# Up projection fed with x g, token scale multiplied in afterwards by GpSimd; first cache pages and first down weights moved

**Profile.** The page is one execution under the profiler, slowest core; times in us unless marked ns, Lnnn a source line. Parts: engine busy times, 40 slices in busy tenths (PEclk is TensorE's granted clock), DMA queues, the critical chain, the costliest instruction groups (busy, mean ns, idle before and its releaser), DMA issues.

```text
span 607.2 us, 11817 instructions
## 1 busy us (share of the span) xinstructions
PE 561.3 (92%) x4490; PEld 484.7 (80%) x4490; DVE 405.7 (67%) x838; ACT 256.6 (42%) x553; POOL 62.3 (10%) x160
## 2 busy tenths in 40 slices
PE   5899989899999999889998997999999999799993
PEld 4899978675675765647576896999999999799993
DVE  4662466488795786967549776577888877844433
ACT  4552342343141330422380162566776576534321
POOL 1000001712111121110100000011111111100000
PEclk9999999999999899998999997999999999899997
DMA  8479994889999999999990254045654454373502
GB/s 293 138 256 370 372 315 145 270 299 345 379 382 383 379 386 379 381 384 384 388 325 11 96 168 152 1 139 174 200 180 138 138 181 148 84 224 118 175 1 78
DMA packets 107834, 142.08 MB, mean 234 GB/s; under 512 B 13181, under 2 KB 70665, under 8 KB 107788
## 3 DMA queue, kind: packets, MB, share of 16 engines
q1 hardware_dynamic: 60124, 91.41, 43.0%
q10 hardware_dynamic: 46896, 47.71, 24.0%
q0 software_dynamic: 768, 2.36, 1.2%
HBM read 137.50 MB, written 6.32 MB: 237 GB/s over the span
## 4 chain that ended last, share of the span: by engine, by line
PE 65%; DMA 12%; SPq 9%; DVE 6%; issue 3%; ACT 3%; DVEq 0%
DMA wbuf<-in_w_in 9%; PE ps L649 9%; PE ps L613 9%; PE ps L651 8%; PE ps L650 8%; SPq L474 5%; PE ps L969 4%; PE ps L971 4%; PE ps L970 4%; PE ps L788 4%; DMA arena_k<-in_cache_diff_k 3%; SPq L465 2%; PE ps L824 2%; SPq L457 2%; DVE arena_k L1339 2%
## 5 line engine op out<-in xcount | busy, mean ns | idle before, releaser
L649 PE MATMUL ps<-xhi,whi 128*128 128x288 f32 x328 | 97.1, 296 | 0.0
L650 PE MATMUL ps<-xlo,whi 128*128 128x288 f32 x328 | 96.8, 295 | 0.0
L651 PE MATMUL ps<-xhi,wlo 128*128 128x288 f32 x328 | 96.4, 294 | 0.0
L1339 DVE STREAM_TRANSPOSE arena_k<-arena_k 128x1024 f32<-128x1024 f32 x64 | 75.9, 1221 | 12.4 <-DMA arena_k<-in_cache_diff_k 12.4
L613 PE MATMUL ps<-hT,wbuf 128*128 128x288 f32 x256 | 67.5, 418 | 0.0
L651 PEld LDWEIGHTS ps<-xhi,wlo 128*128 128x128 f32 x328 | 61.8, 188 | 0.0
L650 PEld LDWEIGHTS ps<-xlo,whi 128*128 128x128 f32 x328 | 61.5, 188 | 0.0
L649 PEld LDWEIGHTS ps<-xhi,whi 128*128 128x128 f32 x328 | 61.4, 187 | 0.0
L613 PEld LDWEIGHTS ps<-hT,wbuf 128*128 128x128 f32 x256 | 48.4, 194 | 14.1 <-issue 1.8
L969 PE MATMUL ps<-fhi,dhi 128*128 128x288 f32 x176 | 53.2, 302 | 4.0 <-issue 4.0
L649 PE MATMUL ps<-xhi,phi 128*128 128x288 f32 x168 | 50.1, 298 | 3.1 <-DVE plo L1344 2.8
(11 more groups left out here) (254 smaller groups left out, 1193.7 us busy)
## 6 DMA issues: line engine op xcount, KB each, us to landing
arena_k<-in_cache_moba_k SPq DMA_DIRECT2D x64, 256.0 KB, 7.2
arena_k<-in_cache_diff_k SPq DMA_DIRECT2D x64, 256.0 KB, 8.4
wbuf<-in_w_up ACTq DMA_DIRECT2D x16, 1024.0 KB, 6.5
arena_v<-in_cache_moba_v SPq DMA_DIRECT2D x56, 256.0 KB, 8.7
arena_v<-in_cache_diff_v SPq DMA_DIRECT2D x56, 256.0 KB, 10.4
wbuf<-in_w_down ACTq DMA_DIRECT2D x8, 1408.0 KB, 6.4
wbuf<-in_w_in ACTq DMA_DIRECT2D x8, 1024.0 KB, 14.6
wbuf<-in_w_gate ACTq DMA_DIRECT2D x8, 1024.0 KB, 13.0
```

The lines of the kernel that those rows point to most:

```text
L649: mm(ps[:, q, 0:TOK], high[:, k, :], xhi[:, k, :], start=(k == 0), stop=False)
L650: mm(ps[:, q, 0:TOK], high[:, k, :], xlo[:, k, :], start=False, stop=False)
L651: last = mm(ps[:, q, 0:TOK], low[:, k, :], xhi[:, k, :], start=False, stop=(k == DT - 1))
L1339: v.transpose(keys[:, g, :], keys[:, g, :]).then_inc(k_turned, 1)
```

**Old kernel.**

- time, median of 3 runs: 610.79 us (607.61 to 612.14)
- profiled execution: time, span: 609.01 us, 607.2 us
- TensorE, VectorE, ScalarE, GpSimd busy: 92%, 67%, 42%, 10%
- input projection (17 to 102 us): TensorE mostly busy, DMA at 368 to 372 GB/s from 45 to 75 us
- second normalisation (368.0 to 375.3 us): TensorE busy 2.77 us of 7.30
- up projection, 375.3 to 410.0 us: granted clock 0.95
- up projection, 410 to 450 us: TensorE busy throughout, VectorE 32.82 us, ScalarE 27.56, GpSimd 5.07; granted clock 1.00
- up to down, 518.0 to 522.0 us: TensorE busy 0.27 us of 4.00
- down projection, 522 to 560 us: granted clock 0.96

**Computes.**

```python
def rmsnorm(x, g):
    xf = x.astype(F32)
    y = xf * lax.rsqrt(jnp.mean(xf * xf, axis=-1, keepdims=True) + EPS)
    return (y * g.astype(F32)).astype(x.dtype)

def conv_ffn(h, prev, w_up, conv_w, conv_b, w_down):
    L = h.shape[1]
    u = h @ w_up
    ext = jnp.concatenate([prev.astype(u.dtype), u], axis=1)
    c = conv_b
    for i in range(CONV_W):                       # CONV_W = 3
        c = c + conv_w[i] * ext[:, i:i + L]
    gate, val = jnp.split(c, 2, axis=-1)
    return (jax.nn.silu(gate) * val) @ w_down, ext[:, L:]

def layer_forward(x, conv_prev, attend, nrm_a, w_in_l, w_gate_l, w_oa, w_ob, w_o, nrm_f, w_up_l, cw, cb, w_dn):
    h = rmsnorm(x, nrm_a)
    qa, ka, va, qd, kd, vd = project(h, w_in_l)   # 3072 columns
    oa, ob = attend(qa, ka, va, qd, kd, vd)       # sampled tokens attend to 8 pages of 128 cached rows each
    x = x + merge(h, oa, ob, w_gate_l, w_oa, w_ob, w_o)
    f, conv_new = conv_ffn(rmsnorm(x, nrm_f), conv_prev, w_up_l, cw, cb, w_dn)
    return x + f, ...                             # then a last rmsnorm; d_model 1024, d_ff 2816
```

**Patch.** Three parts. On SyncE's queue, the values of the first sampled sequence are asked for as soon as the norm vectors are turned (`set_pe`), its keys as soon as x is turned, and the store of the bias lines comes behind them. The up projection multiplies x g (`uhi`, `ulo`), made tile by tile as the residual tiles are added; the token scale is computed between its first matmuls, copied by ScalarE to `rr`, and GpSimd multiplies it into the copied rows `ext` in place (`scale_up`), before ScalarE applies the first tap; GpSimd's low part of the gated product (`lower_ff`) takes its place between those. Of the down weights, the high parts of the first three pieces are made one tile earlier in the last chunk, and the first two low parts within its convolution. Some buffers move.

```diff
@@ -183,11 +183,11 @@
         xhi = nc.alloc_sbuf_tensor_at("xhi", [P, DT, TOK], F32R, offset=at_s)
         xlo = nc.alloc_sbuf_tensor_at("xlo", [P, DT, TOK], F32R, offset=at_s + 4 * DT * TOK)
         fhis = [nc.alloc_sbuf_tensor_at(f"fhi{n}", [P, m, TOK], F32R, offset=at)
-                for n, (at, m) in enumerate(((at_h, 8), (at_o, 8), (at_k, 6)))]
+                for n, (at, m) in enumerate(((at_h, 8), (at_s, 8), (at_k, 6)))]
         flo = nc.alloc_sbuf_tensor_at("flo", [P, FT, TOK], F32R, offset=at_q)
         dhi = nc.alloc_sbuf_tensor_at("dhi", [P, 3, 11, P], F32R, offset=at_v)
         dlos = [nc.alloc_sbuf_tensor_at(f"dlo{n}", [P, 11, P], F32R, offset=at)
-                for n, at in enumerate((at_v + 4 * 4224, at_v + 4 * 5632, at_s + 4 * 4608))]
+                for n, at in enumerate((at_v + 4 * 4224, at_v + 4 * 5632, at_o))]
         at_b = nc.sbuf_base
         bias_s = sb("bias_s", [P, 2, NPG, 32])
         ownS = sb("ownS", [P, DB, 2, NEW])
@@ -205,6 +205,8 @@
         ohi = nc.alloc_sbuf_tensor_at("ohi", [P, 4, DT, P], F32R, offset=at_s)
         mhi = nc.alloc_sbuf_tensor_at("mhi", [P, DT, TOK], F32R, offset=at_k + 4 * 5888)
         mlo = nc.alloc_sbuf_tensor_at("mlo", [P, DT, TOK], F32R, offset=at_k)
+        uhi = nc.alloc_sbuf_tensor_at("uhi", [P, DT, TOK], F32R, offset=at_o)
+        ulo = nc.alloc_sbuf_tensor_at("ulo", [P, DT, TOK], F32R, offset=at_b)
         drr = nc.alloc_sbuf_tensor_at("drr", [P, 4, TOK], F32, offset=at_b)
 
         ident = con[:, C_ID:C_ID + P]
@@ -262,7 +264,7 @@
         nsum, nrr = small[:, 32:35], small[:, 36:39]
         diag2 = arena_q[:, 4608:4992].rearrange("p (t n) -> p t n", n=P)
         up0 = arena_q[:, 0:4096].rearrange("p (h k n) -> p h k n", h=2, k=8)
-        ynat = arena_s[:, 0:3072].rearrange("p (t n) -> p t n", n=D)
+        ynat = arena_s[:, 3328:6400].rearrange("p (t n) -> p t n", n=D)
         dsq = arena_s[:, 4096:4096 + 4 * TOK].rearrange("p (m t) -> p m t", t=TOK)
         ztmp = arena_s[:, 5248:5248 + 2 * TOK].rearrange("p (s t) -> p s t", s=2)
         neglam, dgain = small[:, 0:1], small[:, 1:2]
@@ -329,6 +331,7 @@
             sem(n) for n in ("y_made", "y_turned", "y_copied", "y_squared", "y_summed", "y_meaned", "y_rooted", "y_scaled"))
         y_root_set, y_stored = sem("y_root_set"), sem("y_stored")
         y_added = sem("y_added")
+        rr_set, ext_scaled = sem("rr_set"), sem("ext_scaled")
         y_out = [sem(f"y_out{n}") for n in range(3)]
 
 
@@ -444,10 +447,6 @@
             sp.dma_start(pages[:, :], a["page_table"].rearrange("(o b) g -> o (b g)", o=1)).then_inc(pt_in, 16)
 
 
-            sp.wait_ge(set_up, 5)
-            sp.dma_start(gonce[:, :], Gsb).then_inc(g_out, 16)
-            sp.wait_ge(g_out, 16)
-            sp.dma_start(gdram[:, :, :], gonce[:, :].unsqueeze(1).broadcast_to([HEADS, P, GW])).then_inc(g_out, 16)
             g = gdram[:, :, :]
 
             def page(name, pg):
@@ -481,12 +480,17 @@
 
             sp.wait_ge(pt_in, 16)
             ids = page_ids(0)
-            sp.wait_ge(tile_ready, 4)
+            sp.wait_ge(set_pe, 1)
             for kind in range(2):
                 v_pages(0, kind, range(NPG), ids)
-            sp.wait_ge(tile_ready, 8)
+            sp.wait_ge(x_turned, DT)
+            sp.wait_ge(diag_set, 3)
             for half in range(2):
                 load_k(0, half, ids)
+            sp.wait_ge(set_up, 5)
+            sp.dma_start(gonce[:, :], Gsb).then_inc(g_out, 16)
+            sp.wait_ge(g_out, 16)
+            sp.dma_start(gdram[:, :, :], gonce[:, :].unsqueeze(1).broadcast_to([HEADS, P, GW])).then_inc(g_out, 16)
             for s, (h0, h1) in enumerate(((0, 8), (8, HEADS))):
                 sp.wait_ge(g_out, 32)
                 sp.wait_ge(tile_ready, 20 + 4 * s)
@@ -592,11 +596,28 @@
                     queries(b + 1)
                 shuffle(b)
 
-            for c in range(11):
+            def scale_up(c, q):
+
+                pool.wait_ge(ext_ready, c * 8 + 2 * q + 2)
+                e = ext[:, 4 * (c % 2) + q, :]
+                nc.gpsimd.tensor_tensor(e[:, 2:258], e[:, 2:258], rr[:, 0:SEQ], ALU.mult).then_inc(ext_scaled, 1)
+                new = e[:, 258:306].rearrange("p (b r) -> p b r", r=6)[:, :, 2:6]
+                nc.gpsimd.tensor_tensor(new, new, rr[:, SEQ:TOK].rearrange("p (b t) -> p b t", t=T), ALU.mult
+                                        ).then_inc(ext_scaled, 1)
+
+            def lower_ff(c):
                 pool.wait_ge(f_high, c + 1)
                 high = fhis[c // 4][:, 2 * (c % 4):2 * (c % 4) + 2, :]
                 nc.gpsimd.tensor_tensor(flo[:, 2 * c:2 * c + 2, :], ffT[:, 2 * c:2 * c + 2, :], high.bitcast(F32),
                                         ALU.subtract).then_inc(f_split, 1)
+
+            pool.wait_ge(rr_set, 1)
+            for c in range(11):
+                for q in range(4):
+                    scale_up(c, q)
+                    if q == 2 and c >= 1:
+                        lower_ff(c - 1)
+            lower_ff(10)
             pool.wait_ge(stored, 16 * 6)
             pool.wait_ge(y_stored, 16 * 3)
             pool.wait_ge(conv_out, 16 * 8)
@@ -642,13 +663,13 @@
                     last = turn_x(j, n)
                 last.then_inc(x_turned, 1)
 
-            def split_tile(q, high, low):
+            def split_tile(q, high, low, mhigh=xhi, mlow=xlo):
 
 
                 for k in range(DT):
-                    mm(ps[:, q, 0:TOK], high[:, k, :], xhi[:, k, :], start=(k == 0), stop=False)
-                    mm(ps[:, q, 0:TOK], high[:, k, :], xlo[:, k, :], start=False, stop=False)
-                    last = mm(ps[:, q, 0:TOK], low[:, k, :], xhi[:, k, :], start=False, stop=(k == DT - 1))
+                    mm(ps[:, q, 0:TOK], high[:, k, :], mhigh[:, k, :], start=(k == 0), stop=False)
+                    mm(ps[:, q, 0:TOK], high[:, k, :], mlow[:, k, :], start=False, stop=False)
+                    last = mm(ps[:, q, 0:TOK], low[:, k, :], mhigh[:, k, :], start=False, stop=(k == DT - 1))
                 return last
 
 
@@ -916,32 +937,34 @@
                 for k in range(DT):
                     last = out_part(m, k)
                 last.then_inc(tile_ready, 1)
-            token_sums(hT[:, 0, :], squares_added, summed)
-            pe.wait_ge(diag2_set, 3)
-            for n, (t0, cnt) in enumerate(TOKENS):
-                last = mm(ps[:, 7, t0:t0 + cnt], ones[0:cnt, :], diag2[0:cnt, n, 0:cnt], start=True, stop=True)
-            last.then_inc(rr_spread, 1)
 
             def up(c):
                 for q in range(4):
                     if not first(c):
                         pe.wait_ge(ext_ready, c * 8 + 2 * (q - 3))
                     pe.wait_ge(w_split, c * 4 + q + 1)
-                    split_tile(q, whi[:, q], wlo[:, q]).then_inc(tile_ready, 1)
-
-            pe.wait_ge(mix_taken, 24)
+                    split_tile(q, whi[:, q], wlo[:, q], uhi, ulo).then_inc(tile_ready, 1)
+
+            pe.wait_ge(mix_taken, 23)
             for k in range(DT):
                 pe.wait_ge(x_split, DT + k + 1)
                 for q in range(3):
                     if k == 0:
                         pe.wait_ge(w_split, q + 1)
-                    mm(ps[:, q, 0:TOK], whi[:, q, k, :], xhi[:, k, :], start=(k == 0), stop=False)
-                    mm(ps[:, q, 0:TOK], whi[:, q, k, :], xlo[:, k, :], start=False, stop=False)
-                    last = mm(ps[:, q, 0:TOK], wlo[:, q, k, :], xhi[:, k, :], start=False, stop=(k == DT - 1))
+                    mm(ps[:, q, 0:TOK], whi[:, q, k, :], uhi[:, k, :], start=(k == 0), stop=False)
+                    mm(ps[:, q, 0:TOK], whi[:, q, k, :], ulo[:, k, :], start=False, stop=False)
+                    last = mm(ps[:, q, 0:TOK], wlo[:, q, k, :], uhi[:, k, :], start=False, stop=(k == DT - 1))
                     if k == DT - 1:
                         last.then_inc(tile_ready, 1)
+                if k == 2:
+                    token_sums(hT[:, 0, :], squares_added, summed)
+                if k == 5:
+                    pe.wait_ge(diag2_set, 3)
+                    for n, (t0, cnt) in enumerate(TOKENS):
+                        last = mm(ps[:, 7, t0:t0 + cnt], ones[0:cnt, :], diag2[0:cnt, n, 0:cnt], start=True, stop=True)
+                    last.then_inc(rr_spread, 1)
             pe.wait_ge(w_split, 4)
-            split_tile(3, whi[:, 3], wlo[:, 3]).then_inc(tile_ready, 1)
+            split_tile(3, whi[:, 3], wlo[:, 3], uhi, ulo).then_inc(tile_ready, 1)
             with pe.Fori(1, 11) as i:
                 up(i)
 
@@ -1166,11 +1189,11 @@
                     upper_part(0, 0, j - 3)
                 act.wait_ge(mix_taken, 16 + j + 1)
                 fn(hT[:, j, :], xT[:, j, :], ACT.Square).then_inc(squared, 1)
+                fn(uhi[:, j, :], xT[:, j, :], ACT.Identity, scale=gcol[:, j, 1:2]).then_inc(x_high, 1)
             act.wait_ge(meaned, 2)
             fn(nrr, nsum, ACT.Sqrt).then_inc(rooted, 1)
-            for j in range(DT):
```

(42 more changed lines are left out.)

**Predicted.** TensorE was taken to set the pace where the change acts. Normalisation 6.5, down weights 5 and pages 2, less 2 for GpSimd in the chain, gave 11.5 us: 599 us, range 591 to 607.

**After the run.** The edit cost 2.4% of the run time.

| | before | changed |
|---|---|---|
| time, median | 611.25 us (607.61 to 612.14) | 624.17 us (622.07 to 629.17) |
| ratio | | 1.024, 95% interval 1.0176 to 1.0304 |
| profiled execution: time, span | 609.01, 607.2 us | 629.17, 627.4 us |
| TensorE, VectorE, ScalarE, GpSimd busy | 92%, 67%, 42%, 10% | 91%, 67%, 42%, 22% |
| first up matmul to first down matmul | 375.3 to 521.7 us: 146.4 | 369.7 to 540.5 us: 170.9 |

The changed kernel is slower by 2.4%.

What follows compares the result with a forecast made beforehand.

Steps and rivals of the forecast that it cites:

- the price of GpSimd's multiplications: Up projection: products of 256 and 32 elements take 1.3 us with two handovers, mostly hidden by ScalarE; 2 us taken off.
- The rival that was named: Up projection: GpSimd and VectorE slow each other, 2 us more per 12.8 us chunk, 22 us in all: 619 us; slower 0.06.
- The earlier pages: Input projection: pages moved into the queue's free stretch relieve the later weights, 2 us, perhaps 3, passed on by attention.
- The down weights: Ahead of the down projection: first low weights made two tiles earlier remove the idle time, 4 us, plus about 1 us clock.
- The normalisation: Ahead of the up projection: TensorE goes straight on with x g, 5 us, plus 1.5 us of clock: 6.5 us.
- The part of these sums put down to the clock: Behind the two gaps: granted clock of 0.95 and 0.96 recovers, 1.5 us in the up and about 1 us in the down projection.

**Why the prediction was wrong.**

The forecast was a faster kernel, 599 us, from gains of 13.5 us and a loss of 2 us; the kernel came out slower, 624.17 us against 611.25.

**The step that failed is the price of GpSimd's multiplications.** They were put at 1.3 us per tile with the handovers, mostly hidden behind ScalarE's next high weights, and 2 us in all were taken off. They cost 32 us: without the two products, and so without the token scale, the same kernel takes 592.13 us. The size of a product alone was judged right (0.65 and 0.25 us where nothing blocks it). What was left out is that a GpSimd product and a VectorE instruction that both read two operands from SBUF exclude each other. In the profile a product of 32 elements takes 0.25 us free and 1.23 us where VectorE's 1.2 us of low weights run, ending 0.1 us behind them; those in turn stretch to 1.67 or 1.75 us where a product runs first. The Trainium skill, page "SBUF — State Buffer", section "Who interferes with whom", states that a DVE (VectorE) instruction with two SBUF inputs contends with a GpSimd instruction that reads SBUF and not with one that only writes it. The Trainium skill, same page, section "SBUF: two separate sides", states that whichever of the two starts first keeps the shared ports for its whole instruction and the other blocks fully. The trace agrees with both: the stretched instructions above are those that start second, and memsets in place of the products left the low weights at 1.216 us and the kernel at 592.99 us.

**Why so much came of it.** ScalarE and VectorE feed each other in a loop: ScalarE hands VectorE the first tap of every tile, and its silu of a chunk waits for VectorE's last tap. This loop had next to no room. In the kernel before, VectorE takes up the first taps of two successive chunks 12.60 us apart (450.92 and 463.52 us):

```profile
450.92 0.54 DVE L1682 SCALAR_TENSOR_TENSOR arena_k<-arena_k,vnat 128x304 f32<-128x304 f32 x1 [1.01 <-ACT arena_k L1205]
...
455.17 1.52 DVE L1682 SCALAR_TENSOR_TENSOR arena_k<-arena_k,vnat 128x304 f32<-128x304 f32 x1
...
463.52 0.53 DVE L1682 SCALAR_TENSOR_TENSOR arena_k<-arena_k,vnat 128x304 f32<-128x304 f32 x1 [1.00 <-ACT arena_k L1205]
```

Without the products it is 12.60 us as well (438.20 and 450.80 us). That is the loop's own time and not TensorE's pace, since behind the first chunk ScalarE waits for TensorE only twice, 2.1 us in all (kernel before, 376 to 518 us):

```profile
ACT arena_k L1196 <- PE ps L651: 2.1, 2, 1.7
```

A chunk of TensorE is 96 matmuls, 32 times 0.40 us for three: 12.8 us. The busy share of VectorE, 32.82 of 40 us, hid how close the two are, because VectorE's idle time is the turn of the chunk, in which it waits for ScalarE's silu and the next first tap. So nearly every microsecond added to the loop is paid in each chunk. With the products the same distance is 15.35 us (444.39 and 459.74):

```profile
444.39 0.54 DVE L1701 SCALAR_TENSOR_TENSOR arena_k<-arena_k,vnat 128x304 f32<-128x304 f32 x1 [0.84 <-ACT arena_k L1228]
...
459.74 0.54 DVE L1701 SCALAR_TENSOR_TENSOR arena_k<-arena_k,vnat 128x304 f32<-128x304 f32 x1 [0.84 <-ACT arena_k L1228]
```

That is 2.5 us over TensorE's pace, and ten such distances make about 25 of the 32 us.

**How the 32 us divide.** With the same products done on a buffer aside, where nobody waits for them, the kernel took 603.88 us: 11.8 us come of VectorE being blocked, and the distance of two chunks is then 13.82 us. The other 20.3 us come when ScalarE's first tap needs products that are themselves blocked. The handover by itself costs nothing: with memsets of 0.63 us per tile in the products' place and the wait kept, the kernel took 592.58 us. Nor could the turn be saved while the clash stayed: taking the tap a tile later, one product instead of two, and both together (with GpSimd's low part of the gated product behind the chunk's last tile) gave 619.48, 620.52 and 619.56 us. In the last ScalarE waits for GpSimd just 1.1 us instead of 34.9, but for VectorE 56.4 us instead of 21.7.

**The rival that was named.** A kernel at 619 us, in which GpSimd and VectorE slow each other by 2 us per chunk, stood in the forecast as the strongest way to be wrong, without a row that spoke for it, and it is what happened, with 2.5 us per chunk. Its chance, 0.06, was far too low. The profile before held a sign: where GpSimd's product of 576 elements ran, VectorE's first tap of the tile took 1.52 us instead of 0.54 (455.17 and 450.92 us, shown above). That recurs once in nearly every chunk, so about 1 us of the loop's 12.60 was this clash already.

**The gains were right in kind and too small in sum.** Without the products, in a kernel that leaves out the token scale, they are 18 us, not 13.5.
- The earlier pages were put at 2 to 3 us. Alone they gave 5.3 us (604.68 against 609.95), in the way forecast: the stall of the input projection goes. They are asked for at 28 us instead of 43, not at once, since the queue issues other transfers until 20.4 us and then waits for the page numbers and reads them. In the one profile of the changed kernel this gain is missing (scores at 111.3 us, against 106.6 to 108.9 in every other run with that part): TensorE no longer stalls from 75 to 88 us, but is busy only 13.12 of 15 us from 60 to 75. Why is open.
- The down weights were put at 5 us. Alone they gave 6.6 us (603.35 against 609.95): the gap of 3.95 us was the wait for the first low weights, as argued. In the changed kernel a gap of 4.47 us came back, since the taps that wait for GpSimd hold up ScalarE's first high down weights to 537.43 us.
- The normalisation was put at 6.5 us. What is left of the 18 us without the other two (599.83 against 592.13 us) is about 8 us.
- The part of these sums put down to the clock came as forecast: without the products the granted clock is 1.00 over the first 34.5 us of the up projection and the first 38 us of the down projection, where it was 0.95 and 0.96 before. In the changed kernel, where TensorE waits for low weights, it is 0.95 and 0.96 within the up projection (375 to 410 and 410 to 450 us).

**What to carry to other kernels.**

Before GpSimd is given an elementwise product, look at what VectorE runs at that time: if both read two operands from SBUF, add the durations instead of overlapping them, and expect the short one to last as long as the other's long one. Before a step is put between two engines that feed each other, measure the distance of two turns of their loop, in a stretch where neither waits for the bounding engine, against that engine's pace; a busy share of 80% can go with a loop that has 0.2 us of room in 12.8. Here 13.2 of the 18 us were kept by letting GpSimd multiply only the tiles that start the stage, and forming the operand properly behind them: 597.84 us against 611.01. Most of that is the pages and the down weights, which alone gave 599.83 us; of the 8 us of the normalisation 2 were kept.

**What the runs showed of the hardware.**

- A blocked GpSimd instruction counts as busy: the product of 32 elements has a mean of 1005 ns in the changed kernel and 604 ns on the buffer aside, and takes 0.25 us where it is free (458.78 us in the changed kernel).
- VectorE's convolution taps clash as well, not just the low weights: with GpSimd's low part of the gated product (a tap of 0.53 us takes 1.25 us at 465.70 us in the changed kernel) as with the products of the token scale (0.88 us at 535.86).
- GpSimd's memsets of 480 and 32 elements (0.50 and 0.12 us in every tile) ran beside VectorE at no cost to its low weights (1.216 us).
- A wait that the profile lists under issue (3.95 us ahead of the down projection) was a wait for another engine after all: with the low weights made earlier the first down matmul starts 0.13 us behind the start of the last up matmul.
